# Down projection of an FFN's second half: the last four output chunks block by block, with a second load of their weights

**Profile.** The page is one execution under the profiler, slowest core; times in us unless marked ns, Lnnn a source line. Parts: engine busy times, 40 slices in busy tenths (PEclk is TensorE's granted clock), DMA queues, the critical chain, the costliest instruction groups (busy, mean ns, idle before and its releaser), DMA issues.

```text
span 1543.2 us, 24945 instructions; the slowest of 8 cores (1540.1 to 1543.5 us)
## 1 busy us (share of the span) xinstructions
PE 1337.8 (87%) x8353; PEld 635.2 (41%) x8353; DVE 624.6 (40%) x1148; ACT 637.4 (41%) x1071; POOL 255.5 (17%) x487
## 2 busy tenths in 40 slices
PE   0389999999999996768787887699999999999990
PEld 0145444444444443333343443244444444444440
DVE  1222221035422026786667777666641035322005
ACT  1431112461121455777777787653223371111221
POOL 3012221112221111111121111011111211111100
PEclk9999999999999997888899999899999999999995
DMA  9947875459995354455565666365985756755323
GB/s 198 210 73 104 124 106 77 61 85 139 146 145 78 56 79 69 63 75 77 74 96 78 95 89 91 51 99 87 190 150 74 107 87 122 131 76 71 58 31 111
DMA packets 97803, 151.66 MB, mean 98 GB/s; under 512 B 10128, under 2 KB 32144, under 8 KB 97680
## 3 DMA queue, kind: packets, MB, share of 16 engines
q0 software_dynamic: 69552, 124.09, 56.0%
q1 hardware_dynamic: 28128, 25.98, 5.6%
HBM read 261.05 MB, written 13.05 MB: 178 GB/s over the span
## 4 chain that ended last, share of the span: by engine, by line
PE 75%; DVE 7%; issue 7%; ACT 7%; DMA 3%; ACTq 0%; DVEq 0%; POOL 0%; POOLq 0%
PE pb L636 20%; PE pb L680 20%; PE pb L647 19%; PE pb L1511 6%; DMA ring<-w_ada 3%; PE pb L470 2%; PE pb L1580 2%; DVE tmp L541 1%; DVE regC L2070 1%; DVE regC L2127 1%; PE pb L1643 1%; PE pb L426 1%; ACT L1870 1%; DVE regC L2171 1%; PE pb L730 1%
## 5 line engine op out<-in xcount | busy, mean ns | idle before, releaser
L636 PE MATMUL pb<-regA,ring 128*128 128x512 bf16 x1408 | 335.0, 381 | 0.4 <-ACT regA L1755 0.4
L647 PE MATMUL pb<-regA,ring 128*128 128x512 bf16 x1408 | 333.8, 380 | 0.0
L680 PE MATMUL pb<-regC,ring 128*128 128x512 bf16 x1408 | 314.1, 379 | 1.2 <-DVE modpart L444 1.2
L948 DVE TENSOR_TENSOR regC<-sg,pb 128x512 bf16<-128x512 f32 x176 | 121.0, 688 | 402.8 <-PE pb L647 369.1
L813 ACT ACTIVATE sg<-pb 128x512 f32<-128x512 f32 x176 | 105.0, 597 | 415.4 <-PE pb L636 412.3
L647 PEld LDWEIGHTS pb<-regA,ring 128*128 128x128 bf16 x1408 | 138.2, 98 | 167.3 <-issue 2.1
L680 PEld LDWEIGHTS pb<-regC,ring 128*128 128x128 bf16 x1408 | 137.2, 98 | 164.9 <-issue 1.2
L636 PEld LDWEIGHTS pb<-regA,ring 128*128 128x128 bf16 x1408 | 130.0, 98 | 145.1 <-issue 4.7
L1511 PE MATMUL pb<-regA,ring 128*128 128x512 bf16 x640 | 173.9, 422 | 8.7 <-ACT regC L1836 4.4
L832 ACT ACTIVATE regB<-pb 128x512 f32<-128x512 f32 x64 | 38.2, 596 | 206.0 <-PE pb L680 205.9
L541 DVE SCALAR_TENSOR_TENSOR tmp<-xT_sb,Acoef,rstd 128x512 f32<-128x512 f32 x64 | 45.8, 749 | 187.3 <-ACT rstd L501 147.8
(11 more groups left out here) (248 smaller groups left out, 1331.5 us busy)
## 6 DMA issues: line engine op xcount, KB each, us to landing
ring<-w_in POOLq DMA_DIRECT2D x96, 256.0 KB, 4.6
ring<-w_gate POOLq DMA_DIRECT2D x88, 256.0 KB, 6.0
ring<-w_up POOLq DMA_DIRECT2D x88, 256.0 KB, 5.5
ring<-w_ada POOLq DMA_DIRECT2D x72, 256.0 KB, 6.2
ring<-w_down POOLq DMA_DIRECT2D x64, 256.0 KB, 5.0
ring<-w_out POOLq DMA_DIRECT2D x40, 256.0 KB, 4.6
xT_sb<-xT SPq DMA_DIRECT2D x4, 2048.0 KB, 46.6
yT<-xT_sb SPq DMA_DIRECT2D x4, 2048.0 KB, 9.1
```

The source lines that it names most:

```text
L636: mm = pe.matmul(pg[:], wg[:, c, :], k.hT[bi][:, c, :], start=(c == 0), stop=(c == 7))
L647: mm = pe.matmul(pu[:], wu[:, c, :], k.hT[bi][:, c, :], start=(c == 0), stop=(c == 7))
L680: mm = pe.matmul(py[:], wd[j // 8][:, j % 8, :], k.actT[bi][:, j, :], start=(j == 0), stop=(j == NJ - 1))
L948: dve.tensor_tensor(k.actT[bi][:, j, :], k.sg[n % 2][:], k.pb[2 + n % 2][:], ALU.mult).then_inc(k.dve_act, 1)
```

**Old kernel.**

| what | before |
|---|---|
| time, median of 3 (range) | 1547.65 us (1546.48 to 1713.17) |
| span of the profiled execution, slowest core | 1543.5 us |
| spans of the 8 cores | 1540.1 to 1543.5 us |
| granted TensorE clock, mean by core | 0.953 to 0.958 |
| TensorE / VectorE / ScalarE busy | 1337.8 / 624.6 / 637.4 us |
| DMA: weights' queue, share of 16 engines | 124.09 MB, 56.0% |
| HBM read / written | 261.05 / 13.05 MB |
| `ring<-w_down`, 256 KB each, issue to landing | 5.0 us |
| `yT<-xT_sb`, 2048 KB each, issue to landing | 9.1 us |

**Task.**

```python
def swiglu(h, w_gate, w_up, w_down):
    return (jax.nn.silu(h @ w_gate) * (h @ w_up)) @ w_down      # 1024 -> 2816 -> 1024

h = modulate(rms_norm(x, ln_ffn1_pre), sh1, sc1)
x = x + 0.5 * g1 * rms_norm(swiglu(h, ...), ln_ffn1_post)       # FFN 1
h = modulate(rms_norm(x, ln_mix_pre), shm, scm)
...                                                             # mixer, x = x + gm * ...
x = x + 0.5 * g2 * rms_norm(swiglu(h, ...), ln_ffn2_post)       # FFN 2
```

**Patch.** For odd `p` the steps of output chunks 4 to 7 are ordered by block: all four for block 0, then all four for block 1, each loading its weights anew. Block 0's root is then computed after step 13, and its residual is issued on VectorE behind the rest of the half. In the mixer, the residual of block 0 (block 2 of the sequence) is no longer there. At the end of the kernel the last block is stored in four parts of two chunks.

```diff
+PAIRED = 4
+def down_steps(p):
+    if p % 2 == 0:
+        return [(dc, bi) for dc in range(8) for bi in range(2)]
+    return [(dc, bi) for dc in range(PAIRED) for bi in range(2)] + [(dc, bi) for bi in range(2) for dc in range(PAIRED, 8)]
+def down_loads(p, g):
+    dc, bi = down_steps(p)[g]
+    return bi == 0 or (p % 2 == 1 and dc >= PAIRED)
+def down_used(k, p, g):
+    dc, bi = down_steps(p)[g]
+    if p == 3 and dc >= PAIRED and bi == 0:
+        return k.pe_sdn, 9 + dc
+    return k.pe_down, p * 16 + g + (1 if p % 2 == 1 and dc >= PAIRED else 2)
 ...
 # gpsimd_ffn
-        for dc in range(8):
+        for g, (dc, bi) in enumerate(down_steps(p)):
+            if not down_loads(p, g):
+                continue
             for lo, hi in DPARTS:
-                ring_load(k, ("down", p, dc, lo), k.wd_d[fi][:, dc, lo:hi], (k.pe_down, p * 16 + 2 * dc + 2), hi - lo)
+                ring_load(k, ("down", p, dc, bi, lo), k.wd_d[fi][:, dc, lo:hi], down_used(k, p, g), hi - lo)
 ...
 # tensor_ffn (the loop's body is as before)
-        for dc in range(8):
-            wd = [tensor_ring(k, ("down", p, dc, lo)) for lo, hi in DPARTS]
-            for bi in range(2):
-                g = 2 * dc + bi
+        steps = down_steps(p)
+        for g, (dc, bi) in enumerate(steps):
+            if down_loads(p, g):
+                wd = [tensor_ring(k, ("down", p, dc, bi, lo)) for lo, hi in DPARTS]
 ...
+            if p == 3 and g == 13:
+                tensor_s2(k, 2, k.pb[2][:, 0:NS])
     if fi == 1:
-        tensor_down_square(k, 1, 1, 15)
-        tensor_s2(k, 2, k.pb[2][:, 0:NS])
+        tensor_down_square(k, 1, 1, 7, 1)
 ...
 # scalar_ffn
+            if p % 2 == 1 and g == 13:
+                scalar_rstd(k, k.pb[4], last_y[0])
+            if p == 3 and g == 14:
+                scalar_s2_rs(k, 2, k.pb[2][:, 0:NS])
 ...
 # scalar_half_end
     for bi in range(2):
-        scalar_rstd(k, k.pb[4] if bi == 0 else k.pb[7], k.last_y[bi])
+        if half == 0 or bi == 1:
+            scalar_rstd(k, k.pb[4] if bi == 0 else k.pb[7], k.last_y[bi])
 ...
 # vector_ffn
+        if p == 1:
+            vector_half_residual(k, 1, 0, 28)
     if fi == 1:
         vector_s2(k, 2, k.pe_sdn, 16)
-        for bi in range(2):
-            dve.wait_ge(k.act_y, 64)
-            for c in range(8):
-                vector_residual(k, 2 + bi, c, k.yv[bi][:, c, :], k.G[2])
+        vector_half_residual(k, 3, 0, 60)
         vector_sample_end(k, 2)
+        vector_half_residual(k, 3, 1, 64)
+def vector_half_residual(k, p, bi, copied):
+    k.nc.vector.wait_ge(k.act_y, copied)
+    for c in range(8):
+        vector_residual(k, 2 + bi, c, k.yv[bi][:, c, :], k.G[p - 1])
 ...
 # vector_prompt
-    vector_ffn_residual(k, 2, range(0, 3))
 ...
-        if i == 0:
-            vector_ffn_residual(k, 2, range(3, 8))
 ...
 # sync_all
-    for b in range(4):
+    for b in range(3):
 ...
     sp.wait_ge(k.dve_s2, 15)
     sp.dma_start(out=k.ysT_d, in_=k.xs[:]).then_inc(k.st_out, 16)
-    sp.wait_ge(k.st_out, 16 * 5)
+    for c in range(0, 8, 2):
+        sp.wait_ge(k.dve_x, 58 + c)
+        sp.dma_start(out=k.yT_d[:, c:c + 2, 1536:2048], in_=k.x[:, c:c + 2, 1536:2048]).then_inc(k.st_out, 16)
+    sp.wait_ge(k.st_out, 16 * 8)
```

More of the change, by code:

```diff
@@ L651, in tensor_ffn @@
                 if j == 0 and bi == 0 and half == 1:
-                    tensor_down_square(k, fi, 0, 15)
+                    tensor_down_square(k, fi, 0, 7, 1)
                     if fi == 0:
@@ new lines, in tensor_ffn @@
+        steps = down_steps(p)
+        for g, (dc, bi) in enumerate(steps):
+            if down_loads(p, g):
+                wd = [tensor_ring(k, ("down", p, dc, bi, lo)) for lo, hi in DPARTS]
+            py = k.pb[5 + g % 2]
+            pe.wait_ge(k.dve_act, (p + 1) * 44 - 1 + bi)
+            if g < 2:
+                if p < 2:
+                    pe.wait_ge(k.dve_mod, 5 if p == 0 else 9)
+                else:
+                    pe.wait_ge(*(k.sd.after("S15") if p == 2 else (k.dve_sgu, 2 * NJ)))
+            for j in range(NJ):
+                mm = pe.matmul(py[:], wd[j // 8][:, j % 8, :], k.actT[bi][:, j, :], start=(j == 0),
+                               stop=(j == NJ - 1))
+            mm.then_inc(k.pe_down, 1)
+            if half == fi and bi == 0:
+                tensor_sample_down(k, fi, dc, wd)
+            if p == 2 and bi == 0 and dc < 4:
+                tensor_sample_out(k, 2 * dc)
+                tensor_sample_out(k, 2 * dc + 1)
+            if g:
+                tensor_down_square(k, fi, half, *steps[g - 1])
+                if p < 3 and g <= 8:
+                    for b in range(2):
+                        tensor_squares(k, k.pb[b], g - 1, (k.act_silu, 44 * (p + 1)))
+            if p == 2 and g == 9:
+                tensor_s2(k, 1, k.pb[2][:, 0:NS])
+            if p == 2 and g == 13:
+                tensor_s1(k, 2, k.pb[2][:, NS:2 * NS])
+            if p == 3 and g == 13:
+                tensor_s2(k, 2, k.pb[2][:, 0:NS])
@@ L766, in tensor_s2, with tensor_down_square @@
     mm.then_inc(k.pe_s2, 1)
-def tensor_down_square(k, fi, half, g):
-    dc, bi = g // 2, g % 2
+def tensor_down_square(k, fi, half, dc, bi):
     pe, p = k.nc.tensor, 2 * fi + half
     free = None
-    if g == 0:
+    if dc == 0 and bi == 0:
         if p == 0:
@@ L786, in tensor_down_square @@
         free = (k.m["postL"], 4)
-        if g == 1:
+        if dc == 0:
             pe.wait_ge(*k.sd.after("osb"))
@@ L826, in scalar_ffn @@
         last_y = [0, 0]
-        for g in range(16):
-            dc, bi = g // 2, g % 2
+        for g, (dc, bi) in enumerate(down_steps(p)):
             act.wait_ge(k.pe_down, p * 16 + g + 1)
@@ L844, in scalar_ffn @@
         scalar_half_end(k, 1, 1)
-        scalar_s2_rs(k, 2, k.pb[2][:, 0:NS])
 def scalar_y_free(k, p, bi):
@@ L1422, in tensor_prompt @@
         if n == 0:
-            tensor_down_square(k, 0, 1, 15)
+            tensor_down_square(k, 0, 1, 7, 1)
         if 0 <= n - 1 < NU:
```

**After the run.** Run time went down by 1.1%.

| what | before | after |
|---|---|---|
| time, median of 4 | 1547.72 us | 1529.76 us |
| ratio, 95% interval | | 0.9891 (0.9875 to 0.9908) |
| time of the profiled execution / its slowest core's span | span 1543.5 us | 1529.8 / 1528.6 us |
| spans of the 8 cores | 1540.1 to 1543.5 us | 1525.4 to 1528.6 us |
| granted TensorE clock, mean by core | 0.953 to 0.958 | 0.958 to 0.962 |

In one of the four executions of the kernel after, one die ran at a lower granted clock (0.86 to 0.87 on its cores, against 0.96 on the others) and the time was 1649 us; executions of this kind, which every kernel here has, are left out of the ratios.

What follows compares the result with a forecast made beforehand. The prediction took TensorE to bound both second halves, with VectorE tails behind them. It summed 12.7 us at the kernel's end and 5 us after the first FFN to -18 us: 1530 us, range 1522 to 1541.

Steps and rivals of the forecast that it cites:

- The loads: In the second halves' short steps: doubled loads take 5.2 us a step against 4.96; the ring covers some 2 us in all.
- The rival in which loads at 70% of the rate hold TensorE up: Doubled loads: 7.4 us a step, 39 us lost, ring covers 16, 18 gained: 1553 us; no chance of its own given.
- The residual at the end: End of kernel: first block's eight chunks start near 1502, end near 1514; second block finishes near 1526.5, 8.7 us earlier.
- The last store: End of kernel: store shrinks from 2 MB to 0.5 MB, its time to the span's end from 8.3 to 4.3 us.
- The residual in the mixer: After the first FFN: five residual chunks, 7.2 us, leave the chain; with one root less, 5 us counted.
- the gain of one root: Before the mixer starts: ScalarE computes one root less, 1.3 us.

**Why the total was right and two of its terms were not.**

The main cause of the 17 us is the end of the kernel: with the last FFN half changed alone the time falls by 14.5 us (0.9906, 0.9890 to 0.9922), and in the changed kernel the stretch from the last down matmul to the end of the span shrinks from 36.1 to 21.8 us, on every core within 1 us. Of that, 10.1 us are VectorE's last work (the residual, which scales each output chunk and adds it to `x`, and the sample tokens' end): it starts 6 us before the last matmul ends instead of 4 us behind it. Another 4.1 us are the size of the last store: with that store put back in one piece the kernel took 1534.49 us, 4.6 us more.

- **The loads.** The prediction said that loading four chunks twice would want the DMA engines nearly full, 5.2 us of loads for TensorE's step of 4.96, and that the ring of weight slots, more than two steps ahead, would hide the difference. The outcome was as said: in the first FFN the engines were at a share of 0.90 (540 to 560 us) and then 1.03, with up to 148 GB/s, TensorE waited for no down weights, and the down stage took 82.6 us before and after. The size was a little off: at 148 GB/s the 0.72 MB of a step take 4.9 us by estimate, so there was little to hide. The rival in which loads at 70% of the rate hold TensorE up, 1553 us, did not come about.
- **The residual at the end.** It was predicted to start near 1502 (1500.91 in the trace) and to let the second block finish 8.7 us earlier; counted as the prediction did, from the last residual chunk to the last, it is 9.1 us. The second block did wait for VectorE itself and not for its root, which was ready 3.4 us before.
- **The last store.** The 8.3 us from the last residual chunk to the end of the span were put down to the 2 MB store, and 4.3 us were estimated for 0.5 MB, 4.0 less. On the same count, on the mean of the cores, it was 8.6 us and became 3.4: 5.2 less. The size was estimated well: with the last block stored in one piece the span ended 7.5 us after that chunk, so the four parts are worth 4.1 us. What the term left out is the sample tokens' store of 64 KB: in the old kernel it was issued 1.0 us behind the last block's and landed last on all eight cores, and the new order issues it earlier. The other 1.1 us fit that; no kernel changed this order alone. The Trainium skill, "DMA: Bandwidth & Descriptors", section "Anatomy of one DMA — SWDGE (gpsimd) path", gives a transfer that GpSimd issues a fixed part of about 2.0 us and a part by size. These stores are SyncE's, and the trace has less for them: from issue to landing 2 MB took 6.9 to 7.3 us in that kernel and the last 0.5 MB mostly 2.8 to 2.9 us (3.3 on one core) in the changed one, from which I estimate 1.5 us fixed and 385 GB/s.
- **The residual in the mixer: the step that failed.** Five residual chunks stood on the chain of waits for 7.2 us, ScalarE had one root less to do, and 5 us were counted for both. With the first FFN's half changed alone the time falls by 2.5 us (0.9 to 3.9) and the mixer by 1.1 us on the mean of the cores. Two things ate the rest. The chain of waits names what came last, not by how much: beside the five chunks ran 16 matmuls of 5.5 us, whose result the next step of VectorE needs, and when the chunks were cut to 8 of their 512 columns in the old kernel, VectorE waited 2.81 us there, and ScalarE's logarithm of the next iteration, which opens its scan, came 1.3 us earlier, not 7. And the residual's new place is not free: one chunk of eight ran beside the down stage, as the two `tmp` tiles through which VectorE works are held by ScalarE's shifts until its end, which the prediction had seen; the other seven then held the mixer's first scan to 12.9 us after the mixer's start on every core, though its logarithm started at 9.7 to 11.4. Before, it stood at 12.1 to 13.0, so that the gain of one root (0.7 us at the first tanh on the slowest core, not 1.3) was lost at once.

So 1530 us was met (1529.76) by two errors against each other: the last FFN half gave 14.5 us by its own run instead of 12.7, the first FFN's half 2.5 instead of 5. That the two nearly cancel, to 17 us against 17.7, is luck. One thing stays open: why the mixer of the slowest core gains 3.1 us where the mean gains 1.1. In the two kernels with the residual at its full size in the mixer the slowest of eight cores took 440.2 and 439.6 us in the profiled execution, in the four others 437.1 or 437.2. It is not that one execution alone: over the executions that enter the ratios the span of the slowest core lies on average 3.1 us above the median core's in the kernel before (18 executions, 1.2 to 6.4) and 1.7 us with only the first FFN's half changed (11 executions, 0.3 to 3.9), so of the 2.5 us some 1.1 are the median core's and 1.4 a smaller spread between the cores. What makes the spread no run shows; the granted clock over the mixer, 0.88 to 0.90 on the eight cores before, does not sort them.

**What to carry to other kernels.**

A piece on the chain of waits is worth at most its length, and often much less: before it is counted, look at what runs beside it and is needed next, here 5.5 us of matmuls beside 7.2 us of residual. Work that can only start when a block is complete is moved into the stage ahead by finishing that block earlier; that costs second loads of the weights, which were free here, where a step of TensorE (4.96 us) was no shorter than its loads (4.9 us at 148 GB/s) and the ring ran ahead. At the very end of a kernel the last store is exposed whole, so it pays to make it small, and to see which store really lands last: four parts instead of one were worth 4.1 us of 14.3.

**What the runs showed of the hardware.**

The cast loads reached 148 GB/s written (18 us window, share 1.03) in the first FFN, where the old kernel's 68 GB/s at a share of 0.49 had pointed to 139 GB/s at a full share. The median landing of a 256 KB piece of `w_down` rose only from 5.0 to 5.5 us over the whole kernel; in that window it was 6.3 us, and 7.9 for the mixer's first weights behind it. Stores on SyncE's queue landed sooner at the end of the kernel than the page's median of 9.1 us for 2 MB: that median takes in the first two blocks, stored while weights were loaded (12.4 and 13.1 us on core 1), and at the end, with no weights loading, 2 MB took 7.0 to 7.6 us in the kernel before and 6.9 to 7.3 in the one that stores its last block in one piece.
